# An eight-core encoder step in which ScalarE's copies of weight blocks, VectorE's last taps and the scaling of x change places

**Profile.** One profiled execution on the slowest core, in us unless ns is written; L12 is line 12 of the kernel. 1 busy time (PEld: TensorE's weight loads), 2 busy tenths in 40 slices (PEclk: granted clock), 3 DMA queues, 4 the chain that ended last, 5 costly groups with the idle time before them and its releaser, 6 DMA issues.

```text
span 454.1 us, 5961 instructions; the slowest of 8 cores (447.4 to 454.1 us)
## 1 busy us (share of the span) xinstructions
PE 419.7 (92%) x2157; PEld 329.4 (73%) x2157; DVE 273.2 (60%) x518; ACT 230.2 (51%) x382; POOL 13.1 (3%) x32
## 2 busy tenths in 40 slices
PE   6799999999999779999998999999997899999981
PEld 5576878899998557777675699668985677677740
DVE  5565653042485787988987111035648788988842
ACT  4564453301545755667754360065464767657621
POOL 5000010000001000000000000000000000000000
PEclk9899999999999989999999899999998999999987
DMA  7999355054669998999999679965799599999301
GB/s 195 326 327 292 118 151 175 1 186 141 214 194 267 308 321 255 331 347 328 328 324 333 225 216 327 305 211 190 235 273 325 206 318 329 337 333 330 143 7 51
DMA packets 32916, 111.49 MB, mean 246 GB/s; under 512 B 3912, under 2 KB 5208, under 8 KB 32880
## 3 DMA queue, kind: packets, MB, share of 16 engines
q1 hardware_dynamic: 31136, 105.99, 72.2%
q0 software_dynamic: 1600, 4.79, 3.5%
q10 hardware_dynamic: 144, 0.26, 0.2%
HBM read 109.14 MB, written 1.89 MB: 244 GB/s over the span
## 4 chain that ended last, share of the span: by engine, by line
PE 68%; DVE 17%; ACT 7%; issue 3%; DMA 2%; SPq 1%; ACTq 0%; DVEq 0%
PE banks L654 16%; DVE wlo L1318 10%; ACT whi L1038 5%; PE banks L717 5%; PE banks L696 5%; PE banks L698 5%; PE banks L697 5%; PE banks L771 5%; PE banks L773 5%; PE banks L772 5%; PE banks L679 3%; DMA wraw<-in_wk 2%; PE banks L719 2%; PE banks L886 2%; DVE acc L1398 2%
## 5 line engine op out<-in xcount | busy, mean ns | idle before, releaser
L1318 DVE TENSOR_TENSOR wlo<-wraw,whi 128x1024 fp32r<-128x1024 f32 x121 | 145.5, 1222 | 36.6 <-ACT whi L1038 33.2
L1038 ACT ACTIVATE whi<-wraw 128x1024 fp32r<-128x1024 f32 x121 | 122.5, 1046 | 5.7 <-DMA wraw<-in_wk 3.0
L696 PE MATMUL banks<-whi,xf 128*128 128x512 f32 x176 | 77.7, 442 | 6.2 <-DVE wlo L1318 6.2
L698 PE MATMUL banks<-whi,xf 128*128 128x512 f32 x176 | 70.2, 399 | 0.0
L697 PE MATMUL banks<-wlo,xf 128*128 128x512 f32 x176 | 70.1, 399 | 0.0
L696 PEld LDWEIGHTS banks<-whi,xf 128*128 128x128 f32 x176 | 33.4, 190 | 19.1 <-issue 10.8
L1089 ACT ACTIVATE gel<-acc,par 128x128 f32<-128x128 f32 x44 | 15.3, 395 | 59.5 <-DVE acc L1398 59.5
L771 PE MATMUL banks<-whi,xhl 128*128 128x512 f32 x96 | 39.2, 408 | 5.6 <-DVE wlo L1318 2.9
L717 PE MATMUL banks<-wraw,hid 128*128 128x512 f32 x88 | 43.6, 611 | 0.0
L697 PEld LDWEIGHTS banks<-wlo,xf 128*128 128x128 f32 x176 | 33.5, 191 | 10.3 <-issue 3.8
L698 PEld LDWEIGHTS banks<-whi,xf 128*128 128x128 f32 x176 | 33.4, 190 | 8.1
(11 more groups left out here) (225 smaller groups left out, 555.0 us busy)
## 6 DMA issues: line engine op xcount, KB each, us to landing
wraw<-in_up SPq DMA_DIRECT2D x88, 512.0 KB, 7.2
wraw<-in_down SPq DMA_DIRECT2D x44, 512.0 KB, 8.8
wraw<-in_wv SPq DMA_DIRECT2D x8, 512.0 KB, 16.2
wraw<-in_wo SPq DMA_DIRECT2D x8, 512.0 KB, 5.3
wraw<-in_wout SPq DMA_DIRECT2D x8, 512.0 KB, 4.7
wraw<-in_wka SPq DMA_DIRECT2D x8, 512.0 KB, 9.0
wraw<-in_wqb SPq DMA_DIRECT2D x8, 512.0 KB, 5.5
wraw<-in_wva SPq DMA_DIRECT2D x8, 512.0 KB, 6.0
```

Of the source, the lines that this page charges most:

```text
L696: mm(out, xf[:, i, 0, :], hi, start=(i == 0), stop=False)
L698: ins = mm(out, xf[:, i, 1, :], hi, start=False, stop=(i == KT - 1))
L1038: a(whi[:, s % NSP, :], wraw[:, c % NRAW, :], ACT.Copy).then_inc(w_high, 1)
L1318: v.tensor_tensor(wlo[:, s % NSP, :], wraw[:, c % NRAW, :], fb(whi[:, s % NSP, :]), ALU.subtract).then_inc(w_split, 1)
```

**Timings so far.**

| what | value |
|---|---|
| median of 3 runs | 454.55 us (454.08 to 457.78) |
| the profiled execution's own time | 455.85 us |
| its span on the slowest core, core 4 | 454.1 us |
| spans of the eight cores | 447.4 to 454.1 us |
| core 0, core 2 | 453.8 us, 453.3 us |
| PE busy | 419.7 us, 92% of the span |
| DVE busy | 273.2 us, 60% |
| ACT busy | 230.2 us, 51% |
| PE's mean granted clock, core 4 | 0.975 |

**Reference program.**

```python
def conv_ffn(x, g_norm, w_up, w_conv, b_conv, w_down, prev):
    T = x.shape[1]
    u = rmsnorm(x, g_norm) @ w_up
    a = u[..., :D_FF]
    val = u[..., D_FF:]
    ext = jnp.concatenate([prev.astype(a.dtype), a], axis=1)
    acc = b_conv
    for i in range(CONV_WIDTH):
        acc = acc + w_conv[i] * ext[:, i:i + T]
    h = jax.nn.gelu(acc.astype(jnp.float32)) * val.astype(jnp.float32)
    return h.astype(x.dtype) @ w_down, ext[:, -(CONV_WIDTH - 1):]
...
            x = x + a
...
        f, conv_rows = conv_ffn(x, ...)
        x = x + f
        if l == N_A_LAYERS - 1:
            kv = rmsnorm(x, g_kv_norm) @ w_kv
```

**Modification.** Four lines move. On ACT one more copy stands ahead of each gelu, and with it two copies in place of one or two others stand ahead of tok; after the first layer each half of y is copied and its four pieces of x are scaled before the next half is copied. On DVE the last split block of a layer is subtracted after the last taps and no longer ahead of the last but one low half.

```diff
@@ ACT, ffn
                 for g in range(FG + 1):
                     ahead = s0 + splits_ahead_of(g)
                     end = s0 + FFN_SPLITS
-                    split_until(min(ahead + NSP, end))
+                    split_until(min(ahead + NSP + 1, end))
                     if g:
                         h = g - 1
                         act.wait_ge(conv_ready, base + h + 1)
@@
-                    split_until(min(ahead + NSP + 2, end))
+                    split_until(min(ahead + NSP + 3, end))
                     if g < FG:
                         u = USE[r, "U", g]
@@ ACT, run_a
                     full(act, u)
                     freed(a(ytok[:, c * 512:(c + 1) * 512], bank(u), ACT.Copy), u)
-                for m in range(KT):
-                    copied(act, USE[r, "yT", m // 4])
-                    scaled(m, C_KV, xn)
+                    copied(act, USE[r, "yT", c])
+                    for m in range(4 * c, 4 * c + 4):
+                        scaled(m, C_KV, xn)
@@ DVE, ffn
                     if g:
                         hidden(g - 1)
-                    split_until(min(ahead + 8, end))
+                    split_until(min(ahead + 8, end - 1))
                     if g:
                         low_of_hidden(g - 1)
```

**Predicted.** PE bounds the middle groups; in the openings an idle ACT delays DVE and DVE delays PE. Terms 5.1 + 3.5 + 2.3 + 2.0 + 3.4 + 1.1 = 17.4 us, less 0.85, gave 438.0 us, range 433 to 446.

**After the run.** Change in run time: -3.1%.

| | before | after |
|---|---|---|
| median of the runs beside each other | 455.02 us (454.08 to 457.78) | 441.27 us (439.99 to 441.91) |
| ratio of the times | | 0.9685, 95% interval 0.9636 to 0.9734 |
| the profiled execution's own time | 455.85 us | 441.91 us |
| its span on the slowest core | 454.1 us, core 4 | 440.1 us, core 7 |
| spans of the eight cores | 447.4 to 454.1 us | 435.8 to 440.1 us |

The kernel is 3.2% faster, 13.75 us by these medians. The forecast was 438.0 us with a range of 433 to 446. PE issues the same 2157 matmul instructions in the same order in both kernels, so a stretch can be measured from the start of one matmul to the start of another in either trace.

What follows compares the result with a forecast made beforehand.

Steps and rivals of the forecast that it cites:

- The opening, steps 1 to 6: Openings of both layers: earlier copies cut PE's waits; 5.1 us gained in the first layer, 3.5 us in the second.
- step 1: First layer's opening: copy 6 moves ahead of tok(0), copy 7 takes its place; DVE's pair of subtractions ends 1.15 us sooner.
- step 2: First layer's opening: copy 8 moves ahead of gelu(0), into ACT's wait; DVE's wait of 1.71 us goes.
- The middle groups: Middle of each layer: down block's copy ahead of gelu saves 0.29 us four times per layer, 2.3 us for both.
- The ends: Layers' ends: 0.9 us off PE's 1.87 us wait, 1.1 off 2.15; two clock falls of 1.7 us each gone.
- moving block 54: Layers' ends: with block 54's subtraction behind the last taps, the taps start when T(10) is there, 0.8 us sooner.
- The scaled x: After the first layer: scaling done before y(1) ends the keys' first matmuls' wait, 1.1 us gained.
- The half fall given back: Whole sum: 0.85 us subtracted from the gain because a clock fall could survive on some core.
- Rival (b), the loads: Feed-forward layers: loads become the bound, at most 2 us lost in each layer; 442 us, chance 7%.
- Rival (c), the queue: Each group: tok stands behind a copy with 0.1 us to spare, late by up to 1.3 us; 464 us, 7%.
- (a): Openings stay bound by DVE and tok; only two 1.71 us waits go, clock falls remain; 444 us, chance 17%.
- (d): Whole kernel: no gain, the ring through taps, gelu and hidden sets the pace; 454 us, chance 7%.

**Why the prediction held, and where it was off.**

**The opening, steps 1 to 6**, held to a few tenths. Shifted 1.0 us earlier, as core 7 began the layer that much later than core 4 before, gelu(0) starts at 151.9 (forecast 151.9), up(2,0) at 153.1 (153.2), the down block at 160.6 (160.9). The waits left are 0.37, 0.50, 0.85 and 0.56 us against the forecast 0.3, 0.6, 1.0 and 0.8 (beyond the pace of 0.24; the rows count from the modelled end of the matmul ahead). DVE and ACT, core 7:

```profile
149.61 1.23 DVE L1318 TENSOR_TENSOR wlo<-wraw,whi 128x1024 fp32r<-128x1024 f32 x1 [0.72 <-ACT whi L1038]
...
152.75 1.22 DVE L1318 TENSOR_TENSOR wlo<-wraw,whi 128x1024 fp32r<-128x1024 f32 x1
...
160.36 1.22 DVE L1318 TENSOR_TENSOR wlo<-wraw,whi 128x1024 fp32r<-128x1024 f32 x1
...
152.87 0.70 ACT L1089 ACTIVATE gel<-acc,par 128x128 f32<-128x128 f32 x2 [1.04 <-DVE acc L1398]
```

The two waits of 1.71 us in the earlier trace rows are gone, and 1.87 became 0.72, where the prediction's sign was none above 0.5. Where the line ahead of gelu stood alone, 1.85 stayed: step 1 is the line ahead of tok, step 2 the line ahead of gelu.

**The middle groups** gave the forecast 1.15 us in the second layer and, with fewer loads, 1.14 in the first; the lower bound from PE's idle time, 0.4 us, did not hold where loads were late (0.28). Without them more than PE's idle time is gained, since PE is counted busy for the 0.39 us of a matmul where the pace is 0.24.

**The ends.** The wait left was forecast at 1.2 us and is 1.25 and 1.24 on core 7, without a fall. But the step that gives 0.8 us of it to moving block 54 failed: with the other lines in place its old place is as good or 0.2 us better. What made the taps start in time is the copy made earlier. The 0.35 us lost to wlo(54) is the 0.2 just named.

**The scaled x** gave, in the kernel with the loads cut, 21.65 - 17.96 = 3.7 us together with the first layer's end, the forecast sum; the keys' wait is 0 where the earlier trace rows had 1.07. **The half fall given back** was not needed on the slowest core; with the loads cut, the six terms there sum to 18.0 us against 17.4.

**Rival (b), the loads**, is the step that failed: it should have been in the sum. I set the spare of 6.3 us against an equal gain, and then counted it as a rival with 7%. But that was the gain up to the late groups; by the end of the layer the prediction's own terms make 5.1 + 1.15 + 0.9 + 1.7 = 8.85 us, some 2.5 more than the spare. The first layer's work became some 9 us shorter, its loads no quicker: the last block lands 94.7 to 98.0 us after the first up matmul before, 97.1 to 98.8 after, and the least time from landing to copy fell from 5.3 to 6.7 us to zero on every core. The cost of 2 us was near the 3.1 measured; that it falls on both layers was wrong, for the second layer keeps 0.3 to 2.4 us to spare. The measured 441.27 us is nearer to this rival's 442 than to 438.0.

One difference between the layers, which I had overlooked, shows in POOL's queue (core 7):

```profile
142.19 0.53 POOL L1777 DMA_DIRECT2D kc<-in_cache_k  x1 [77.53 <-DVE x L1341]
142.71 0.53 POOL L1778 DMA_DIRECT2D vc<-in_cache_v  x1
143.23 0.56 POOL L1781 DMA_DIRECT2D out_c<-cst  x1
...
323.02 0.53 POOL L1806 DMA_DIRECT2D gfin<-in_g_final  x1 [21.60 <-DVE x L1341]
```

The first three move 1.31 MB while the first layer's loads run, all within 17.2 us of its first up matmul; in the second layer it is 0.52 MB, of gfin. Counted from the first up matmul, the 10th block lands at the same time in both layers (-0.2 and 0.0 us, medians of eight cores), the 19th 2.8 us later in the first, and the last 3.1 us later (97.9 against 94.8): the layer's lag arises while those transfers run. An estimate from the 0.79 MB more and the 319 GB/s of the earlier trace rows is 2.5 us. No kernel with these transfers elsewhere was run, so that they are the cause is not shown.

The windows of the first layer show 309 to 329 GB/s at a share of 0.99 to 1.01, so by the row the loads bind. The Trainium skill, page "DMA: Bandwidth & Descriptors", section "Where 436 GB/s comes from", has about 358 GB/s per core as the limit of HBM; by it, as the prediction worked out, they would not have.

**Rival (c), the queue**, decided where the late loads hurt. In groups with loads in time tok is not late. ACT is through with the copy ahead of it and waits for PE's result, with more to spare than the 0.1 us (core 7):

```profile
199.36 0.69 ACT L1099 ACTIVATE tok<-banks,rstd 128x512 f32<-128x512 f32 x1 [0.35 <-PE banks L698]
```

Where a load is late, all that stands behind the copy is late with it, tok in one order, the high half in another. That agrees with the Trainium skill, page "TensorE: Matmul & The Clock Gate", section "Architectural detail: the array is 16× 32×32, not 1× 128×128", by which ACT takes its queue strictly in order. Rivals (a) and (d) did not come about.

**What stays open.** The forecast's sum was 17.4 us less 0.85; the spans differ by 14.0. The 3.1 us of loads and the slowest core's 1.0 us later start make up the difference, with some 1.6 us more gained than forecast (0.85 of it the half fall). So the time lies in the range by misses that partly cancel, while the steps of the openings held by their mechanism. The start lies ahead of anything that was changed and ranges from 137.4 to 142.6 us over cores and profiles; its cause was not looked for. An order in which the last copy stands behind hidden(9)'s high half, so that nothing waits behind a late load, was not run, nor one with POOL's three transfers at another time.

**What to carry to other kernels.**

When a ring of engines is tightened, compare the gain with the time that each load has to spare between landing and first use: what exceeds it is not gained, and a load that was hidden becomes the bound at the end of the stretch first. Count what other queues move in the same stretch too. An instruction that may wait for a load should stand behind those that others wait for, since an engine that takes its queue in order passes the delay on to all of them. Two lines that each seem needed may do the same work: try each with and without the other before crediting it.

**What the runs showed of the hardware beyond that.**

- A wait of 2.25 us ahead of the last down block was followed by a fall of the clock in the second layer on all eight cores of one kernel and on three of eight in another, with the same instructions around it; after waits of 1.24 and 1.53 us in that place none followed. A fall can't be forecast from the length of the wait alone.
- With all eight cores loading, the blocks of a layer came at the same rate in both layers once POOL's transfers were through: 45 blocks of 0.524 MB from the 21st to the last took 73.2 us in the first and 72.8 us in the second (medians of eight cores), 322 and 324 GB/s. What set the layers apart lay in the first 22 us.
